# A later block of products moved ahead of a small one, one product moved in the last pair, two sums turned in the first

## The chip, the cores and the metric

The kernel runs on the eight cores of one Trainium2 chip, each with its own share of the tokens and the same program. The metric is the time of one launch in microseconds on the device, that of the slowest core. A core works with five engines: TensorE (PE) for matmuls, VectorE (DVE), ScalarE (ACT), GpSimd (POOL) and SyncE (SP), which issues DMAs. Each engine runs its own instructions in the order of the program and waits for the others through semaphores.

## What is computed

One layer of a diffusion backbone over 32 prompt sequences of 256 tokens and four latent sequences of 1024 tokens, width 1024, hidden width 2816. The layer is a SwiGLU feed-forward part, a mixer with two branches (retention in both directions, and a spatial gating in chunks of 128 tokens), and a second SwiGLU part; each part is wrapped in RMS norms with modulation. The parts that the change touches are the spatial gating and the second feed-forward part:

```python
u = jax.nn.gelu(u)
vsn = (vsn * g_sg.astype(jnp.float32) + b_sg.astype(jnp.float32)).astype(h.dtype)
vsn = vsn.reshape(B, n, CHUNK, N_SG_GROUPS, SG_GROUP)
sp = jnp.einsum('gij,bnjgc->bnigc', w_sp, vsn) + b_sp.T[:, :, None]
sg_out = (u * sp.reshape(B, L, SG_WIDTH)) @ w_sg_br
y = (gate_r * ret_out + gate_s * sg_out) @ w_out
x = x + 0.5 * mo(8) * _rms(_swiglu(hh, w_ffn2_in, w_ffn2_out), g_norm[5])
```

## The kernel before

Each core has 1536 tokens as 12 chunks of 128. Chunks 0 to 7 are the first group (G = 0, two tiles of 512 tokens), chunks 8 to 11 the second group (G = 1, one tile). Weights stream as 512 KB slots through twelve buffers (sb_W0 to sb_W11); POOL issues their DMAs in order as TensorE frees a buffer. The sequence of the program is written out by hand in `order`: it calls `on(step, ...)` in one sequence, and each engine's program takes from it the steps that it knows. Within one step the order of an engine's instructions is that of its own function.

**The spatial gating of a group.** For each chunk, step `vs` makes 32 matmuls; ScalarE applies a gelu, VectorE takes mean and variance, POOL the power, and VectorE writes the normalised chunk vn (`vn`, L1748). A u block (`u`) is eight matmuls of 128x512 for 128 features, with a gelu on ScalarE into one of three buffers (`tring`, sb_tmp). A spatial product (`sp`) is four matmuls of 128x128, one for each chunk of the tile, into one bank; VectorE reads it with L1759 and multiplies it by the u block with L1762 (called su e for feature block e). So the fourth matmul of a second group's `sp` needs chunk 11's vn, and L1762 of block e frees the buffer for the u block e + 3. The banks of u and sp come from a ring of eight. Before the first `sp` of the second group stand the u blocks 0, 1 and 2; then sp and u alternate, and the last three sp have no u block between them. Behind the last sp begins the step `gates`: eight matmuls gr, eight gs, eight ret and eight sg for each feature block. The sg product reads all eight su, so it waits for the last, su 7.

**The second feed-forward output.** Two chunks are taken plainly, the other ten as five pairs n = 0 to 4 (`yp`). A pair is a two by two block product done in seven products of eleven matmuls of 128x512, numbered 1 to 7; three banks X, Y, Z hold the sums. Products 1, 6, 7 and 4 go one onto another into X, 5 and 3 into Y, 2 into Z. Between two products into X, ScalarE copies the bank out (L1153), and the next product waits for that copy. VectorE adds a bank onto a copy: yc12 (bank Y onto half of t1, needs product 3), yc22 (bank X onto r5, needs product 7), yc11 (bank Z onto the other half of t1, needs product 2), all at L1513. Product 4 goes onto bank X behind that and waits for yc22. In even pairs t1 is sb_t1 and r5 is sb_MT, in odd pairs sb_U and sb_Sfbf. ScalarE then squares the three results (L1159), POOL makes the two scales (L1853, L1856), and VectorE scales and adds to the residual (L1525 to L1536; in the last pair, `yp_last`, L1549 and L1554). SP stores the rows.

TensorE's order is 1, 2, 5, 6, 3, 7 in pair 0; 1, fourth of pair 0, 5, 6, 3, 7, 2, 4 in pair 1; 1, 5, 6, 3, 7, 2, 4 in pairs 2 and 3; 1, 2, 5, 6, 7, 3, 4 in pair 4. In pair 0 VectorE sums yc12, yc22, yc11, and ScalarE squares in that order too.

Of the kernel before, what the change touches and what calls it, by code (L numbers as in the profile page):

```python
# [135 lines left out]
def chunks(G):  # L136
    return range(0, 8) if G == 0 else range(8, 12)


def tiles(G):  # L140
    return (0, 1) if G == 0 else (2,)
# [6 lines left out]
PAIRS = (12 - PLAIN) // 2  # L148


def rows_of(n):

    return PLAIN + 2 * n, PLAIN + 2 * n + 1


def steps7(L):
    return 2 * (NJ - FIRST7[L])
# [11 lines left out]
def order(on):  # L169
# [115 lines left out]
    for G in range(2):  # L285
        first, last = chunks(G)[0], chunks(G)[-1]
        blocks = [(e, t) for e in range(8) for t in tiles(G)]
        for i in range(first, last + 4):
            if first + (G == 0) <= i <= last:
                on("q", G, i)  # L290
            if first <= i - 2 <= last:
                on("o", G, i - 2)
            if i == last + 3:
                on("vs", G, first + 1)
                on("u", G, *blocks[0])
            if first <= i - 1 <= last:
                on("kq", G, i - 1)
                on("uf", G, i - 1)
                on("qd", G, i - 1)
            for j, t in FILL.get(i, ()) if G else ():  # L300
                on("hid", 2, j, t)
            if first <= i - 3:
                on("rgT", G, i - 3)
            if first <= i - 2 <= last:
                on("norm", G, i - 2)
            if first <= i - 1 <= last:
                on("sc", G, i - 1)
            if first + (G == 0) <= i <= last:
                on("qa", G, i)
            if first + (G == 0) <= i - 1 <= last:  # L310
                on("g", G, i - 1)
            if first <= i - 2 <= last:
                on("rg", G, i - 2)
            if i == last + 2:
                on("vs", G, first)
        on("vn", G, first)
        for i, c in enumerate(chunks(G)[2:]):
            on("vs", G, c)
            if c == last:
                on("u", G, *blocks[1])  # L320
                on("u", G, *blocks[2])
            on("vn", G, c - 1)
        on("vn", G, last)
        for i, (e, t) in enumerate(blocks):
            on("sp", G, e, t)
            if G == 0 and i in (4, 10):
                on("ada", 5 if i == 4 else 6)
            if G == 0 and i in (6, 8, 10):
                on("gsum", (i - 6) // 2)
            if i + 3 < len(blocks):  # L330
                on("u", G, *blocks[i + 3])
        on("ring", G)
        for e in range(8):
            for t in tiles(G) if G or e == 0 else ():
                on("gates", G, e, t)
            if G == 0 and e:
                on("gates7", e)
            if G == 0 and e == 2:
                on("ada", 7)
            if G == 0 and e in (0, 4):  # L340
                on("mt", 6 if e == 0 else 7)
        if G == 0:
            for c in range(8):
                on("W", 0, c)
                if c >= 2:
                    on("sq", 2, c - 2)
                    on("pre", 2, c - 2)
                on("post", 1, c)
                if c >= 3:
                    on("T", 2, c - 3)  # L350
                if c == 7:
                    for q in range(4):
                        on("mod", 2, 0, q)
                if c == 2:
                    on("K", 1, 11)
            on("sq", 2, 6)
            on("pre", 2, 6)
            on("K", 1, 10)
            on("T", 2, 5)
            on("sq", 2, 7)  # L360
            on("pre", 2, 7)
            on("UB", 11)
            on("K", 1, 9)
            on("T", 2, 6)
            on("UB", 10)
            on("T", 2, 7)
            for q in range(4):
                on("mod", 2, 1, q)
            on("hid", 2, 0, 0)
            on("K", 1, 8)  # L370
            on("UB", 9)
            on("hid", 2, 1, 0)
            on("UB", 8)
# [39 lines left out]
def build_program():  # L413
# [20 lines left out]
    with es:  # L434
# [101 lines left out]
        def by64(ap):  # L536
            return ap.rearrange("p (a q) -> p a q", q=64)

        def t1_(n, half=None):

            rows = slice(0, 16) if half is None else slice(8 * half, 8 * half + 8)
            buf = hidden.bitcast(F32)[:, 0:16, 0:64] if n % 2 else by64(t1[:])
            return buf[:, rows, :]

        def r5_(n):
            return (MT[:], Sf32)[n % 2]
# [114 lines left out]
        def pe_prog(pe):  # L661
            held = []

            def W(name):
                return Wt[slots.at(name) % NSLOT]

            def mm(out, lhsT, rhs, start, stop, *names, again=False):
                ins = pe.matmul(out, lhsT=lhsT, rhs=rhs, start=start, stop=stop, skip_group_check=again)  # L668
                if names:
                    ins.then_inc(*m.up("pe_sum", *names))  # L670
# [185 lines left out]
            def yp(n):  # L856

                ca, cb = rows_of(n)

                def H(cidx, fh):  # L860
                    return lambda k: hidden[:, 11 * fh + k, cidx * 128:(cidx + 1) * 128]

                def B(q):
                    return lambda k: W(("w2", 2, k))[:, q * 512:(q + 1) * 512]

                def S(i):
                    return lambda k: hsum_(n, i)[:, k, :]

                def Tb(i):
                    return lambda k: bsum_(i, k)  # L870

                def product(bank, before, left, right, ready, start, *names):
                    for k in range(11):
                        for x in m.need("pe", *before, ("w", ("w2", 2, k)), *ready(k)):
                            pe.wait_ge(*x)
                        mm(ps[:, bank, :], left(k), right(k), start and k == 0, k == 10, *(names if k == 10 else []), again=not start)

                x0 = (0, 5)[n % 2]
                bx, fx = banks.give(x0, 1, ("yX", n), ("y_read", 2, cb))
                bz, fz = banks.give((1, 6)[n % 2], 1, ("yZ", n), ("yc11", n))  # L880
                by, fy = banks.give((4, 7)[n % 2], 1, ("yY", n), ("yc12", n))
                hl = [("hlo", 2, steps7(2) - 1), ("hhi", 2, steps7(2) - 1)]

                def fourth(i):
                    product(banks.at(("yX", i)), (), H(rows_of(i)[1], 1), Tb(4), lambda k: [("bt", 4, k), ("yc22", i)], False, ("yP4", i))

                second = lambda: product(bz, fz, H(ca, 1), B(2), lambda k: hl, True, ("yP2", n))
                product(bx, fx, H(ca, 0), B(0), lambda k: hl, True, ("yP1", n))
                if n == 1:
                    fourth(0)  # L890
                if n in (0, PAIRS - 1):
                    second()
                product(by, fy, S(1), Tb(1), lambda k: [("hs", n, 1), ("bt", 1, k)], True, ("yP5", n))
                product(bx, (), S(2), Tb(2), lambda k: [("hs", n, 2), ("bt", 2, k), ("yr1", n)], False, ("yP6", n))
                third = lambda: product(by, (), S(4), B(3), lambda k: [("hs", n, 4), ("yr5", n)], False, ("yP3", n))
                if n < PAIRS - 1:
                    third()
                product(bx, (), H(cb, 0), Tb(3), lambda k: [("hs", n, 3), ("bt", 3, k), ("yr2", n)], False, ("yP7", n))
                if n == PAIRS - 1:
                    third()  # L900
                elif n:
                    second()
                if n:
                    fourth(n)
# [410 lines left out]
        def dve_prog(v):  # L1315
# [185 lines left out]
            def yp(n):  # L1501
                ca, cb = rows_of(n)
                X, Y, Z = (ps[:, banks.at((nm, n)), :] for nm in ("yX", "yY", "yZ"))
# [6 lines left out]
                def add(out, src, done, *ready):  # L1510
                    for w in m.need("dve", *ready):
                        v.wait_ge(*w)
                    v.tensor_tensor(out=out, in0=out, in1=src, op=ALU.add).then_inc(*m.up("dve_tile", (done, n)))  # L1513

                if n == PAIRS - 1:
                    yp_last(n, add)
                    return
                add(t1_(n, 1), by64(Y), "yc12", ("yP3", n), ("yr2", n))
                add(r5_(n), X, "yc22", ("yP7", n), ("yr5", n))
                add(t1_(n, 0), by64(Z), "yc11", ("yP2", n), ("yr1", n))  # L1520
                if n == 0:
                    hs34(1)
# [715 lines left out]
```

## Time and profile before

| | us |
|---|---|
| median of 3 runs | 1192.26 |
| lowest and highest | 1191.94, 1192.79 |
| the profiled execution, its own time | 1193.46 |
| span of its slowest core (core 7), first to last instruction | 1191.6 |
| spans of all cores | 1189.3 to 1191.6 |
| TensorE busy on core 7 | 1129.8 (95%) |
| VectorE, ScalarE, POOL busy | 717.5, 480.4, 318.8 |

The rows below come from that one execution. Times in them are microseconds from the start of the span of the core that is shown. In a timeline the first number is the start, the second the length from there to the end of the last instruction of the row, and what stands in brackets at the end is the idle time ahead of the row and the instruction that ended it. Ends of matmuls are modelled, so lengths of TensorE's rows overlap a little; the distance of two starts is the better measure.

### The profile page before, as it was taken

The numbers are of one execution on the slowest core, as the hardware profiler recorded it, in microseconds if no ns is written. First come the engines' busy times: TensorE is split into PE (matmuls) and PEld (weight loads), VectorE is DVE, ScalarE is ACT, GpSimd is POOL, SyncE is SP. The second block draws the span as 40 slices with busy tenths as digits, with TensorE's granted clock in tenths as the row PEclk, the third lists the DMA queues.
The fourth block names the chain that finished last, engine by engine and source line by source line (L and its number), as shares of the span: only waits on it lengthen the run. The fifth ranks groups of instructions, "written<-read, shape, count | busy, mean of one in ns | idle before, by whom it ended". The sixth has DMA issues, their size and how long they took to land.

```text
span 1191.6 us, 19659 instructions; the slowest of 8 cores (1189.3 to 1191.6 us)
## 1 busy us (share of the span) xinstructions
PE 1129.8 (95%) x6482; PEld 582.1 (49%) x6482; DVE 717.5 (60%) x1302; ACT 480.4 (40%) x890; POOL 318.8 (27%) x469
## 2 busy tenths in 40 slices
PE   1599999999999989999999999999999999999996
PEld 1344566654444545545444444554444466664442
DVE  0237777762343889868555476656235467776864
ACT  1444544441322537842233264472124245451222
POOL 3211344321113024422323242322112224330122
PEclk9999999999999999999999999999999999999999
DMA  9997966844339872439997579699998848443342
GB/s 174 193 217 99 150 96 106 157 69 115 106 107 183 214 130 67 78 65 139 180 169 114 91 204 195 120 146 159 169 174 166 129 67 126 59 66 89 107 142 88
DMA packets 44018, 155.73 MB, mean 131 GB/s; under 512 B 5624, under 2 KB 5904, under 8 KB 43920
## 3 DMA queue, kind: packets, MB, share of 16 engines
q0 software_dynamic: 27312, 97.66, 53.4%
q1 hardware_dynamic: 14880, 50.53, 14.5%
q10 hardware_dynamic: 1728, 6.29, 1.4%
q8 instruction: 54, 0.88, 0.3%
q14 instruction: 44, 0.36, 0.1%
HBM read 226.93 MB, written 25.19 MB: 212 GB/s over the span
## 4 chain that ended last, share of the span: by engine, by line
PE 85%; DMA 4%; DVE 4%; ACT 2%; issue 2%; POOL 1%; DVEq 0%; ACTq 0%; SPq 0%; POOLq 0%
PE ps L668 84%; DMA sb_W<-w_all 2%; DMA sb_U<-x_in 2%; PE ps L767 1%; ACT sb_U L1232 0%; DVE sb_Sa L1667 0%; ACT sb_xn L1251 0%; DVE sb_hT L1430 0%; PE ps L946 0%; ACT sb_U L1261 0%; PE ps L982 0%; DVE sb_W L1477 0%; DVE sb_U L1720 0%; DVE sb_Sb L1667 0%; POOL sb_W L1845 0%
## 5 line engine op out<-in xcount | busy, mean ns | idle before, releaser
L668 PE MATMUL ps<-sb_hT,sb_W 128*128 128x512 bf16 (+1 forms) x1828 | 382.3, 360 | 5.4 <-DMA sb_W<-w_all 5.1
L668 PEld LDWEIGHTS ps<-sb_hT,sb_W 128*128 128x128 bf16 x1828 | 177.0, 98 | 177.3 <-issue 15.0
L668 PE MATMUL ps<-sb_W,sb_U 128*128 128x512 bf16 x918 | 202.9, 379 | 0.2 <-DVE sb_t L1439 0.2
L668 PE MATMUL ps<-sb_W,sb_hT 128*128 128x512 bf16 x768 | 171.1, 379 | 1.0 <-DVE sb_U L1453 0.7
L1845 POOL DMA_DIRECT2D sb_W<-w_all x186 | 103.5, 562 | 256.2 <-PE ps L668 238.1
L668 PEld LDWEIGHTS ps<-sb_W,sb_U 128*128 128x128 bf16 x918 | 89.3, 98 | 105.5 <-issue 0.4
L668 PEld LDWEIGHTS ps<-sb_W,sb_hT 128*128 128x128 bf16 x768 | 74.0, 98 | 86.2 <-issue 2.6
L668 PE MATMUL ps<-sb_U,sb_W 128*128 128x512 bf16 (+1 forms) x532 | 116.1, 367 | 0.0
L1853 POOL TENSOR_SCALAR sb_ssq<-sb_ssq 128x1 f32<-128x1 f32 x72 | 22.8, 317 | 283.9 <-ACT sb_junk L1141 111.6
L1904 POOL TENSOR_TENSOR sb_W<-sb_W 128x512 bf16<-128x512 bf16 x30 | 41.3, 1375 | 162.5 <-DVE sb_xn L1587 81.9
L668 PEld LDWEIGHTS ps<-sb_U,sb_W 128*128 128x128 bf16 x532 | 52.0, 98 | 56.6
L1189 ACT ACTIVATE sb_tmp<-ps 128x384 f32<-128x384 f32 x60 | 29.5, 491 | 107.7 <-PE ps L668 53.8
L1141 ACT ACTIVATE sb_junk<-ps 128x1024 bf16<-128x1024 f32 x26 | 26.6, 1024 | 111.3 <-PE ps L668 111.3
L1439 DVE SCALAR_TENSOR_TENSOR sb_t<-ps,sb_ssq,sb_RG 128x1024 f32<-128x1024 f32 x17 | 21.8, 1284 | 71.7 <-POOL sb_ssq L1856 71.7
L668 PE MATMUL ps<-sb_U 128*128 128x256 bf16 (+2 forms) x296 | 50.2, 284 | 6.8 <-ACT sb_U L1232 4.2
L1453 DVE TENSOR_TENSOR sb_U<-sb_tmp,ps 128x512 bf16<-128x512 f32 x42 | 28.6, 683 | 42.2 <-PE ps L668 34.5
L1605 DVE TENSOR_TENSOR sb_U<-sb_tmp,ps 128x384 bf16<-128x384 f32 x60 | 32.9, 549 | 30.6 <-PE ps L668 30.6
L668 PE MATMUL ps<-sb_hT,sb_U 128*128 128x384 bf16 (+1 forms) x225 | 49.3, 351 | 0.8 <-ACT sb_t L1153 0.8
L1613 DVE TENSOR_TENSOR sb_tmp<-sb_tmp,ps 128x384 f32<-128x384 f32 x60 | 33.2, 554 | 27.2 <-PE ps L668 23.5
L1856 POOL TENSOR_TENSOR sb_ssq<-sb_ssq,sb_cols 128x1 f32<-128x1 f32 x72 | 46.6, 647 | 10.8 <-POOL sb_ssq L1853 0.2
L1176 ACT ACTIVATE sb_tmp<-ps 128x512 f32<-128x512 f32 x42 | 24.8, 596 | 56.1 <-PE ps L668 31.3
L1134 ACT ACTIVATE sb_hT<-ps 128x1024 bf16<-128x1024 bf16 x36 | 36.5, 1019 | 25.7 <-PE ps L767 25.7
(269 smaller groups left out, 1602.6 us busy)
## 6 DMA issues: line engine op xcount, KB each, us to landing
sb_W<-w_all POOLq DMA_DIRECT2D x186, 512.0 KB, 12.5
xs<-sb_xb SPq DMA_DIRECT2D x24, 512.0 KB, 4.1
sb_xb<-xs SPq DMA_DIRECT2D x24, 512.0 KB, 5.5
sb_U<-x_in SPq DMA_DIRECT2D x12, 512.0 KB, 18.9
sb_xb<-x_in SPq DMA_DIRECT2D x12, 512.0 KB, 5.8
y_out<-sb_xb SPq DMA_DIRECT2D x11, 512.0 KB, 3.9
st_out<-sb_Sb ACTq DMA_DIRECT2D x6, 512.0 KB, 10.1
st_out<-sb_Sa ACTq DMA_DIRECT2D x5, 512.0 KB, 7.9
```

The lines of the kernel that those rows point to most:

```text
L668: ins = pe.matmul(out, lhsT=lhsT, rhs=rhs, start=start, stop=stop, skip_group_check=again)
L1134: a.activation(out=hT[:, :, cidx * 128:(cidx + 1) * 128], in_=src.rearrange("p (k q) -> p k q", q=128), func=AF.Copy).then_inc(*m.up("act_ ...
L1141: a.activation(out=two(junk[:]), in_=pair(b), func=AF.Square, scale=1.0 / 32, accum_out=ssq[:, n:n + 1]).then_inc(*m.up("act_tile", ("post ...
L1176: a.activation(out=tmp3[:, i, :], in_=ps[:, banks.at(("a_ps", L, j, t)), :], func=AF.Silu).then_inc(*m.up("act_tile", ("silu", L, j, t)))
L1189: a.activation(out=held7["r1"][n % 2], in_=x, func=AF.Copy).then_inc(*m.up("act_tile", ("r1", L, n)))
L1453: v.tensor_tensor(out=hidden[:, j, t * 512:(t + 1) * 512], in0=tmp3[:, i, :], in1=ps[:, banks.at(("b_ps", L, j, t)), :], op=ALU.mult).then ...
L1605: v.tensor_tensor(out=hidden[:, j, 768 * p:768 * p + 384], in0=held7["r1"][n % 2], in1=ps[:, banks.at(("X", L, n)), 0:384], op=ALU.mult).t ...
L1613: v.tensor_tensor(out=r1, in0=r1, in1=ps[:, banks.at(("Z", L, n)), 0:384], op=ALU.add).then_inc(*m.up("dve_tile", ("c11", L, n)))
L1845: g.dma_start(out=Wt[i % NSLOT][:], in_=w_all[WIDX[key]]).then_inc(*m.up(f"w{i % NSLOT}", ("w", name), step=16))
L1853: g.tensor_scalar(out=col, in0=ssq[:, n:n + 1], scalar1=EPS, scalar2=more, op0=ALU.add, op1=ALU.add).then_inc(*m.up("pool_tile", ("eps", n)))
L1856: g.tensor_tensor(out=col, in0=col, in1=half[:, 0:1], op=ALU.pow).then_inc(*m.up("pool_tile", done))
L1904: g.tensor_tensor(out=A21, in0=A11, in1=A21, op=ALU.subtract).then_inc(*m.up("pool_tile", ("ssum", L, j, 2)))
```

## The change

Three edits, all of them order.

1. In `order`, for G = 1 the u block 3 is issued ahead of the first `sp`, and behind each sp comes u block i + 4 in place of i + 3.
2. In TensorE's `yp`, for the last pair the second product moves from ahead of the fifth to between the sixth and the seventh.
3. In VectorE's `yp`, for pair 0 the sum yc12 moves from ahead of yc22 to behind it.

```diff
         on("vn", G, last)
+        if G:
+            on("u", G, *blocks[3])
         for i, (e, t) in enumerate(blocks):
             on("sp", G, e, t)
...
-            if i + 3 < len(blocks):
-                on("u", G, *blocks[i + 3])
+            if i + 3 + G < len(blocks):
+                on("u", G, *blocks[i + 3 + G])
...
-                if n in (0, PAIRS - 1):
+                if n == 0:
                     second()
...
                 if n < PAIRS - 1:
                     third()
+                else:
+                    second()
                 product(bx, (), H(cb, 0), Tb(3), lambda k: [("hs", n, 3), ("bt", 3, k), ("yr2", n)], False, ("yP7", n))
...
-                add(t1_(n, 1), by64(Y), "yc12", ("yP3", n), ("yr2", n))
+                if n:
+                    add(t1_(n, 1), by64(Y), "yc12", ("yP3", n), ("yr2", n))
                 add(r5_(n), X, "yc22", ("yP7", n), ("yr5", n))
+                if n == 0:
+                    add(t1_(n, 1), by64(Y), "yc12", ("yP3", n), ("yr2", n))
```

TensorE at the spatial products of the second group, before. The rows with sb_W5, sb_W6, sb_W7 and sb_W8 are u blocks, those with sb_wspT spatial products, sb_W9 holds the weights of gr and gs, sb_W10 those of ret and sg:

```order
L668 MATMUL ps<-sb_hT,sb_W5 128x512 x8
L668 MATMUL ps<-sb_hT,sb_W6 128x512 x8
L668 MATMUL ps<-sb_wspT,sb_U 128x128 x4
L668 MATMUL ps<-sb_hT,sb_W6 128x512 x8
L668 MATMUL ps<-sb_wspT,sb_U 128x128 x4
...
L668 MATMUL ps<-sb_hT,sb_W8 128x512 x8
L668 MATMUL ps<-sb_wspT,sb_U 128x128 x12
L668 MATMUL ps<-sb_hT,sb_W9 128x512 x16
L668 MATMUL ps<-sb_U,sb_W10 128x512 x16
```

The same place after:

```order
L670 MATMUL ps<-sb_hT,sb_W5 128x512 x8
L670 MATMUL ps<-sb_hT,sb_W6 128x512 x16
L670 MATMUL ps<-sb_wspT,sb_U 128x128 x4
L670 MATMUL ps<-sb_hT,sb_W7 128x512 x8
...
L670 MATMUL ps<-sb_hT,sb_W8 128x512 x8
L670 MATMUL ps<-sb_wspT,sb_U 128x128 x16
L670 MATMUL ps<-sb_hT,sb_W9 128x512 x16
L670 MATMUL ps<-sb_U,sb_W10 128x512 x16
```

One u block has moved from behind the first spatial product to ahead of it, and at the end four spatial products stand in a row where three stood. The other engines' rows are the same in both kernels at this place.

TensorE in the last pair, before, from the end of pair 3's fourth product (sb_RA, sb_Sa and sb_Sb hold its operand) to the last matmul. The products are told by their operands: 1 and 2 read sb_W with sb_U, 5 reads sb_W with sb_xn, 6 sb_hT with sb_tmp, 7 sb_hT with sb_U, 3 sb_W with sb_tmp:

```order
L668 MATMUL ps<-sb_W,sb_U 128x512 x22
L668 MATMUL ps<-sb_W,sb_xn 128x512 x11
L668 MATMUL ps<-sb_hT,sb_tmp 128x512 x11
L668 MATMUL ps<-sb_hT,sb_U 128x512 x11
L668 MATMUL ps<-sb_W,sb_tmp 128x512 x11
L668 MATMUL ps<-sb_RA,sb_U 128x512 x4
```

After:

```order
L670 MATMUL ps<-sb_W,sb_U 128x512 x11
L670 MATMUL ps<-sb_W,sb_xn 128x512 x11
L670 MATMUL ps<-sb_hT,sb_tmp 128x512 x11
L670 MATMUL ps<-sb_W,sb_U 128x512 x11
L670 MATMUL ps<-sb_hT,sb_U 128x512 x11
L670 MATMUL ps<-sb_W,sb_tmp 128x512 x11
L670 MATMUL ps<-sb_RA,sb_U 128x512 x4
```

The eleven matmuls of the second product have moved from behind the first to between the sixth and the seventh.

VectorE in pair 0, before; sb_C and sb_W6 take operand sums of pair 1, the rows that read ps are the three sums:

```order
L1490 TENSOR_TENSOR sb_U<-sb_C,sb_U 128x1408
L1513 TENSOR_TENSOR sb_t1<-sb_t1,ps 128x512
L1513 TENSOR_TENSOR sb_MT<-sb_MT,ps 128x512
L1513 TENSOR_TENSOR sb_t1<-sb_t1,ps 128x512
L1498 TENSOR_TENSOR sb_W6<-sb_U 128x1408
```

After:

```order
L1494 TENSOR_TENSOR sb_U<-sb_C,sb_U 128x1408
L1517 TENSOR_TENSOR sb_MT<-sb_MT,ps 128x512
L1517 TENSOR_TENSOR sb_t1<-sb_t1,ps 128x512 x2
L1502 TENSOR_TENSOR sb_W6<-sb_U 128x1408
```

The sum onto sb_MT (yc22) is now the first of the three; nothing else on VectorE has moved.

## Rows read from the trace of the kernel before

**Rows 1.** The cores: span from first to last instruction, mean granted TensorE clock.

```profile
core 4: 1191.4 us, clock 0.997
...
core 7: 1191.6 us, clock 0.997
```

**Rows 2.** TensorE's waits, 700 to 1192: engine, line, releaser, total us, times, longest.

```profile
PE ps L668 <- DVE sb_U L1748: 1.9, 2, 1.2
PE ps L668 <- ACT sb_t L1153: 0.8, 1, 0.8
PE ps L668 <- DVE sb_MT L1513: 0.8, 1, 0.8
```

**Rows 3.** Timeline of TensorE, core 7, second group's spatial products.

```profile
809.11 0.28 PE L668 MATMUL ps<-sb_wspT,sb_U 128*128 128x128 bf16 x2
...
811.54 0.22 PE L668 MATMUL ps<-sb_wspT,sb_U 128*128 128x128 bf16 x1 [1.25 <-DVE sb_U L1748]
...
822.80 0.83 PE L668 MATMUL ps<-sb_wspT,sb_U 128*128 128x128 bf16 x12
823.47 3.62 PE L668 MATMUL ps<-sb_hT,sb_W 128*128 128x512 bf16 x16
826.92 3.62 PE L668 MATMUL ps<-sb_U,sb_W 128*128 128x512 bf16 x16
```

**Rows 4.** Cores 7, 4: stretch, length, TensorE busy, granted clock, DMA share, GB/s.

```profile
811.60:814.30 2.70, 2.70 (x9) 0.62 0.97 133
...
813.30:816.00 2.70, 2.69 (x16) 1.00 0.60 91
```

**Rows 5.** Timeline of TensorE, core 4: the same wait on chunk 11.

```profile
813.04 0.22 PE L668 MATMUL ps<-sb_wspT,sb_U 128*128 128x128 bf16 x1 [1.24 <-DVE sb_U L1748]
```

**Rows 6.** Timeline of VectorE, core 7, the last three spatial products.

```profile
823.29 0.75 DVE L1759 SCALAR_TENSOR_TENSOR sb_t<-ps,sb_cols,sb_C 128x512 f32<-128x512 f32 x1 [0.34 <-PE ps L668]
...
826.35 0.75 DVE L1759 SCALAR_TENSOR_TENSOR sb_t<-ps,sb_cols,sb_C 128x512 f32<-128x512 f32 x1
827.27 0.69 DVE L1762 TENSOR_TENSOR sb_U<-sb_t,sb_tmp 128x512 bf16<-128x512 f32 x1 [0.17 <-DVE sb_t L1759]
```

**Rows 7.** Timeline of TensorE, core 7, last pair: products 5, 6, 7.

```profile
1169.50 2.54 PE L668 MATMUL ps<-sb_W,sb_xn 128*128 128x512 bf16 x11
1171.88 2.54 PE L668 MATMUL ps<-sb_hT,sb_tmp 128*128 128x512 bf16 x11
1175.25 2.53 PE L668 MATMUL ps<-sb_hT,sb_U 128*128 128x512 bf16 x11 [0.84 <-ACT sb_t L1153]
```

**Rows 8.** Timeline of TensorE, core 7: fourth products of pairs 0 and 1.

```profile
1114.88 1.02 PE L668 MATMUL ps<-sb_RA,sb_U 128*128 128x512 bf16 x4 [0.80 <-DVE sb_MT L1513]
...
1126.75 2.54 PE L668 MATMUL ps<-sb_W,sb_U 128*128 128x512 bf16 x11
1129.14 1.02 PE L668 MATMUL ps<-sb_RA,sb_U 128*128 128x512 bf16 x4
```

**Rows 9.** Timeline of VectorE, core 7: pairs 0 and 1, then the last pair.

```profile
1113.46 0.68 DVE L1513 TENSOR_TENSOR sb_t<-sb_t,ps 128x512 f32<-128x512 f32 x1
1114.06 0.68 DVE L1513 TENSOR_TENSOR sb_MT<-sb_MT,ps 128x512 f32<-128x512 f32 x1
...
1117.94 1.28 DVE L1525 SCALAR_TENSOR_TENSOR sb_t<-sb_t,sb_ssq,sb_RG 128x1024 f32<-128x1024 f32 x1 [1.00 <-POOL sb_ssq L1856]
...
1121.14 0.75 DVE L1533 SCALAR_TENSOR_TENSOR sb_qdec<-ps,sb_ssq,sb_RG 128x512 f32<-128x512 f32 x1 [0.52 <-POOL sb_ssq L1856]
...
1128.32 0.68 DVE L1513 TENSOR_TENSOR sb_Sfbf<-sb_Sfbf,ps 128x512 f32<-128x512 f32 x1
...
1177.89 0.69 DVE L1513 TENSOR_TENSOR sb_MT<-sb_MT,ps 128x512 f32<-128x512 f32 x1 [1.31 <-PE ps L668]
1179.63 0.69 DVE L1549 TENSOR_TENSOR sb_MT<-sb_MT,sb_RB 128x512 f32<-128x512 f32 x1 [1.04 <-ACT sb_junk L1159]
```

**Rows 10.** Timeline of ScalarE, core 7: the first square of pair 0.

```profile
1114.29 0.63 ACT L1159 ACTIVATE sb_junk<-sb_t 128x512 bf16<-128x512 f32 x1 [6.63 <-DVE sb_t L1513]
```

## The prediction

> **What bounds the kernel now.** I read the spans of the cores first, then TensorE's waits over the last 490 us, then the timelines of TensorE and VectorE around each wait. TensorE is the bound: in the stretch that the change touches the view has seven entries, and the three largest are the ones the diff aims at: 1.9 us in two waits on VectorE's L1748, 0.8 us on ScalarE's L1153, 0.8 us on VectorE's L1513 [rows 2]. Whatever shortens TensorE's queue there shortens the span, unless another wait takes its place.
>
> The spans need a second look. Core 7 ends at 1191.6 and core 4 at 1191.4 [rows 1], for different reasons. On core 7 the 1.9 us wait is followed by a granted clock of 0.62, that is a mixture of the levels 1.2 and 2.4 GHz [rows 4]; on core 4 the clock stays 1.00 behind the same wait [rows 4]. From the last small product behind the wait to the end core 7 takes 1191.6 − 811.54 = 380.06 us [rows 1, 3] and core 4 takes 1191.4 − 813.04 = 378.36 [rows 1, 5]. The fall of the clock thus costs 1.70 us where it happens; core 4 has no fall but came 1.50 us late to the place. The metric is the slowest core, so both kinds count.
>
> The Trainium skill, page "TensorE: Matmul & The Clock Gate", section "The HAM clock gate", says that throttled is the default, that activity lifts it, and that the loss of one and the same kernel varies from run to run. The two kinds of core above agree with it.
>
> **Part 1: the second group's fourth u block goes ahead of its first spatial product.** Before, the first spatial product starts at 809.11 but its fourth matmul must wait for the last normalised chunk until 811.54, and the fourth u block stands behind it [rows 3]. Eight matmuls of a u block take half of the sixteen from 823.47 to 826.92, 1.73 us [rows 3]. After the change they run from 809.11 to 810.84, inside the wait. The chunk's own chain (ScalarE, VectorE, POOL) isn't touched, so the fourth small matmul still issues at 811.54, and what stood behind it comes 1.73 us sooner.
>
> What is late next: VectorE. The spatial products are read there in two instructions each, and the sg product of the first gates block waits for the last of them, su7. Before, three spatial products stood in a row at the end, at 822.80 [rows 3]; VectorE began on them at 823.29, 0.49 later, needed (826.35 − 823.29) / 2 = 1.53 us for each, and ended the eighth at 827.27 + 0.69 = 827.96 [rows 6]. The sg product was planned for 826.92 + 1.73 = 828.65, so 0.69 us were to spare. After, four stand in a row. Call T the issue of the first of them. su7 ends at T + 0.49 + 3 × 1.53 + (827.96 − 826.35) = T + 6.69; with the 0.14 us that pass from the end of a VectorE result to the matmul that waits for it (0.14 from 1114.06 + 0.68 = 1114.74 to 1114.88 [rows 8, 9]) sg can start at T + 6.83. TensorE wants it at T + 4/3 × (823.47 − 822.80) + 3.45 + 1.73 = T + 6.07. VectorE is free at T, as the spatial products ahead come every 1.95 us (1.73 and 0.22) and take 1.53. So a new wait of 0.76 us appears and part 1 keeps 1.73 − 0.76 = 0.97 us. Bounds: 0.7 (VectorE starts a little later) to 1.73 (the wait is hidden). ScalarE's u gelus need three buffers that VectorE frees; the eighth gelu then starts some 2.2 us behind T, four before su7 asks for it. The eight-bank ring turns by one place; each bank then has a reader done over 1 us ahead.
>
> The clock: the 2.4 us in which TensorE did four small matmuls shrink to a wait of about 0.5 us, and the new one has 0.76. Waits of 0.84 and 0.8 us elsewhere [rows 2] are followed by full speed on this core: the product behind the 0.8 us one, at 1114.88, runs its first four matmuls in 1.02 us, as the one at 1129.14 that waited for nothing long [rows 8]. I therefore take it that the falls go: 1.70 us for each core that had one, nothing for the others. The slowest core's share lies between: nothing where a late core like 4 sets the time, 1.70 where a core with a fall does.
>
> **Part 2: the last pair's second product between sixth and seventh.** Before, the sixth starts at 1171.88 and the seventh at 1175.25, where a product takes 1171.88 − 1169.50 = 2.38 us [rows 7]: 0.99 us lost, as the seventh overwrites what ScalarE must first copy. After, the second product's 2.38 us lie there and cover a turnaround of 0.99. What loses cover: the fifth and sixth come 2.38 us earlier. The sixth waits for a copy behind the first, with the fifth (2.38 us) over it: enough. The operand sums on VectorE are done long before. The second product then ends at 1171.88 + 2.38 = 1174.26, and its sum (yc11) starts 0.26 later, at 1174.52, as 1177.89 stands 0.26 behind 1175.25 + 2.38 [rows 7, 9]. From a sum's start to the multiply behind its square are 1179.63 − 1177.89 = 1.74 us [rows 9], so that multiply stands at 1176.26 and ends 0.6 later, at about 1176.9. The next sum (yc22) is ready for 1177.89 − 0.99 = 1176.90: it fits with nothing to spare, and the tail behind it (ScalarE, POOL, VectorE, store) moves up whole. Gain 0.99; bounds 0.8 and 1.0.
>
> **Part 3: two sums of the first pair turned.** The fourth product of pair 0 waits for the second sum, which runs at 1114.06; in first place it runs at 1113.46, 0.60 us sooner [rows 9], and so does the product. But the 0.60 is given back one pair later. The fourth product of pair 1 needs that pair's yc22, which ends at 1128.32 + 0.68 = 1129.00, and starts at 1129.14 [rows 8, 9]: already at the 0.14 us of a result just in time. That sum ends a row of VectorE work without a gap from 1121.14 on, in front of which the scaling of 1117.94 waits for POOL, and that for the three squares of ScalarE, which begin at 1114.29 behind the yc12 sum [rows 9, 10]. yc12 is now 0.60 later, hence the squares, hence 1117.94 becomes 1118.54; its two instructions last until 1121.14 (1121.14 − 0.52 − 1117.94 = 2.68, so 1121.2). The unbroken row starts when it did, within 0.1 us, and TensorE meets it again at about 1129.1 to 1129.2. Net 0; bounds −0.1 and +0.6.
>
> **The sum.** On a core without a fall 0.97 + 0.99 + 0 = 1.96 us, on one with a fall 3.66. On the profiled execution: core 7 to 1187.9, core 4 to 1191.4 − 1.96 = 1189.4, which becomes the slowest, so 2.2 us off the span of 1191.6. The execution took 1193.46, 1.86 over its span, while the median of the runs shown is 1192.26. Which core was slowest in those I can't see. In the same stretch five of eight cores have less than full clock in this execution (core 7's row [rows 4] stands for the five), and core 4 is the only one that is late by over 1.2 us, so the slowest core was more often one with a fall: I take 3.0 us, between 2.2 and 3.66. 1192.26 − 3.0 = 1189.3.
>
> **The rivals.**
> Chances in brackets.
> - Forecast [0.50]: falls gone, 0.76 us wait before sg, part 3 nil. 1188.6 to 1190.3.
> - Less is given back [0.18]: VectorE's four products go faster than the row of three did, or pair 1 keeps the 0.60. For it: both rest on margins of a few tenths. Against: the spacing of 1.53 is measured. 1189.3 − 0.76 − 0.6 = 1187.9.
> - The clock still falls [0.21] on the slowest core behind the sg wait: 1.96 − 1.70, or only 1.96 if it had fallen before. 1190.3 to 1192.0. For it: full speed held behind 0.8 us once in each place, but here 0.5 and 0.76 us lie within 15 us.
> - The other side [0.04]: half clock behind all three short waits (before the last small matmul, before sg, before pair 1's fourth product), 1.70 each. With one the sum is still a gain of 0.3, from the second on it is a loss; with three −1.96 + 5.10 = +3.1: 1195.4.
> - The cores' lateness at the start hides all of it [0.07]: a core late by 3 us more than core 4 here. 1190 to 1192.3.
>
> The skill's section, taken by its own rule (activity keeps the clock up), speaks for the forecast; that it leaves the moment to chance is what the third case is for. The numbers above rest on the rows alone.
>
> **How the numbers follow.** A change of 0.2% is 2.4 us, about what a measurement of this kernel can tell from none: under 1189.9 counts as faster. Of the forecast's 0.50 some 0.36 lie there, all of the second case's 0.18, some 0.04 of the others: 0.58. Slower by that much: the 0.04. The rest, 0.38, is within. The range takes the forecast, the second case and the upper part of the third: 1187.6 to 1191.2.
>
> **What would show it.** Timeline after: no wait over 0.6 us at the first spatial product; a wait of about 0.76 us on VectorE's second spatial instruction at the first sg product; granted clock 1.00 on all cores from 809 to 817; the last pair's products 2.38 us apart without a gap; the wait of pair 0's fourth product at 0.3 us in place of 0.8, and a new one of some 0.6 us at pair 1's. Wrong if the sg wait is missing, if pair 1's fourth product follows at once, or if clocks under 1.00 remain.

## The result, and the profile after

The changed kernel takes 1189.61 us in the median of its runs, against 1192.37 for the kernel before in the same comparison: 2.76 us less, ratio 0.9976 with a 95% interval of 0.9966 to 0.9986. These two medians are over all thirteen runs of each kernel, while every ratio, and every median further below, leaves out the runs in which the cores of a die showed a lower mean clock and took far longer: without them the two are 1189.55 and 1192.36.

The spans of its profiled execution. Core 5 is the slowest; the execution took 1189.14 us, 1.84 over the span.

```profile
core 2: 1186.0 us, clock 0.998
...
core 5: 1187.3 us, clock 0.998
```

TensorE's waits of the changed kernel from 700 us on, core 5 (as in rows 2; L1769 was L1762, L1755 was L1748, L1517 was L1513).

```profile
PE ps L670 <- DVE sb_Sfbf L1517: 1.1, 1, 1.1
...
PE ps L670 <- DVE sb_U L1769: 0.6, 1, 0.6
...
PE ps L670 <- DVE sb_U L1755: 0.4, 1, 0.4
...
PE ps L670 <- DVE sb_MT L1517: 0.2, 1, 0.2
```

All three entries of rows 2 have shrunk: 1.9 to 0.4, 0.8 on ScalarE to nothing, 0.8 on sb_MT to 0.2. Two are new: 0.6 on L1769 (the sg product) and 1.1 on sb_Sfbf (the fourth product of pair 1).

The second group's spatial products, TensorE's timeline on core 5, answering to rows 3:

```profile
809.42 0.33 PE L670 MATMUL ps<-sb_wspT,sb_U 128*128 128x128 bf16 x3
810.12 0.22 PE L670 MATMUL ps<-sb_wspT,sb_U 128*128 128x128 bf16 x1 [0.37 <-DVE sb_U L1755]
810.34 1.89 PE L670 MATMUL ps<-sb_hT,sb_W 128*128 128x512 bf16 x8
...
817.91 1.06 PE L670 MATMUL ps<-sb_wspT,sb_U 128*128 128x128 bf16 x16
818.80 3.62 PE L670 MATMUL ps<-sb_hT,sb_W 128*128 128x512 bf16 x16
822.26 1.89 PE L670 MATMUL ps<-sb_U,sb_W 128*128 128x512 bf16 x8
824.75 1.46 PE L670 MATMUL ps<-sb_U,sb_W 128*128 128x512 bf16 x6 [0.60 <-DVE sb_U L1769]
```

Three of the first product's four matmuls now go at once, and only the last one waits, 0.37 us. The sg product starts 824.75 − 822.26 = 2.49 us behind ret, where 1.73 is due: 0.76 us late. VectorE ends su7 just ahead of it (timeline of VectorE, core 5, as in rows 6):

```profile
818.40 0.75 DVE L1766 SCALAR_TENSOR_TENSOR sb_t<-ps,sb_cols,sb_C 128x512 f32<-128x512 f32 x1 [0.33 <-PE ps L670]
...
823.91 0.69 DVE L1769 TENSOR_TENSOR sb_U<-sb_t,sb_tmp 128x512 bf16<-128x512 f32 x1 [0.17 <-DVE sb_t L1766]
```

The stretch behind the wait on core 5, with the columns of rows 4 (here all engines are listed before the clock); the clock is 1.00, where core 7 of before had 0.62:

```profile
810.10:812.80 2.70, 2.68 (x16) 1.40 (x17) 1.69 (x3) 0.60 (x1) 2.11 (x4) 1.00 0.41 71
```

The last pair, answering to rows 7, products 6, 2, 7 and 3 of core 5:

```profile
1166.20 2.54 PE L670 MATMUL ps<-sb_hT,sb_tmp 128*128 128x512 bf16 x11
1168.57 2.54 PE L670 MATMUL ps<-sb_W,sb_U 128*128 128x512 bf16 x11
1170.95 2.54 PE L670 MATMUL ps<-sb_hT,sb_U 128*128 128x512 bf16 x11
1173.32 2.54 PE L670 MATMUL ps<-sb_W,sb_tmp 128*128 128x512 bf16 x11
```

They stand 2.37 to 2.38 us apart, without a gap. VectorE on the same core, with the multiply behind the first sum and the sum yc22 that follows it:

```profile
1173.02 0.69 DVE L1556 TENSOR_TENSOR sb_t<-sb_t,sb_RB 128x512 f32<-128x512 f32 x1 [1.04 <-ACT sb_junk L1163]
1173.63 0.68 DVE L1517 TENSOR_TENSOR sb_MT<-sb_MT,ps 128x512 f32<-128x512 f32 x1
```

The first two pairs, answering to rows 8:

```profile
1107.64 2.54 PE L670 MATMUL ps<-sb_W,sb_U 128*128 128x512 bf16 x11
1110.38 1.02 PE L670 MATMUL ps<-sb_RA,sb_U 128*128 128x512 bf16 x4 [0.20 <-DVE sb_MT L1517]
...
1122.25 2.54 PE L670 MATMUL ps<-sb_W,sb_U 128*128 128x512 bf16 x11
1125.84 1.02 PE L670 MATMUL ps<-sb_RA,sb_U 128*128 128x512 bf16 x4 [1.05 <-DVE sb_Sfbf L1517]
```

Pair 0's fourth product is now 1110.38 − 1107.64 − 2.38 = 0.36 us late. Pair 1's, which was on time, is 1125.84 − 1122.25 − 2.38 = 1.21 us late.

**One measure for every core.** What a core has behind it when it comes to the spatial gating varies by some 2 us, as much as the whole effect: the small matmul that waits for chunk 11 starts at 810.94 on core 1 of the kernel before and at 813.04 on core 4. But the time from that matmul to the end of the span, which is the span less its start, doesn't vary so. In the kernel before it is 378.36 to 378.44 us on the three cores that kept their clock, and 380.03 to 380.14 on the five that didn't. In the changed kernel it is 377.12 to 377.22 on all eight. I call it the tail of a core and use it in all runs below. So a core without a fall gained 1.22 us and one with a fall 2.90; the launch gained 2.76, which fits a kernel before whose slowest core nearly always had a fall. Runs without a trace don't show the fall itself; e5 below, which takes away nothing but the falls, bears it out.

### The profile page after: what moved, and what is told of

Same layout as the page of the kernel before. It is cut to its first block, busy times and chain, and to the rows that moved or that the text cites. A ratio compares the mean times of both kernels' runs of the same rounds, so it can differ in the third digit from the quotient of the medians.

```text
span 1187.3 us, 19657 instructions; the slowest of 8 cores (1186.0 to 1187.3 us)
## 1 busy us (share of the span) xinstructions
PE 1128.9 (95%) x6482; PEld 581.8 (49%) x6482; DVE 717.2 (60%) x1302; ACT 480.2 (40%) x890; POOL 319.2 (27%) x469
## 4 chain that ended last, share of the span: by engine, by line
PE 84%; DVE 5%; DMA 4%; issue 3%; ACT 2%; POOL 1%; DVEq 0%; SPq 0%; ACTq 0%; POOLq 0%
PE ps L670 82%; DMA sb_W<-w_all 2%; DMA sb_U<-x_in 2%; PE ps L769 1%; DVE sb_Sa L1674 0%; ACT sb_U L1236 0%; ACT sb_xn L1255 0%; DVE sb_hT L1434 0%; PE ps L950 0%; ACT sb_junk L1163 0%; POOL sb_ssq L1863 0%; DVE sb_Sb L1674 0%; PE ps L986 0%; DVE sb_W L1481 0%; POOL sb_ssq L1860 0%
```

## The experiments

Each kernel was timed beside the kernel before, and the ratio is to that one; the times are medians. The tails are those of the eight cores of the profiled execution, rounded to 0.1.

| run | us | ratio to before (95%) | tails, us |
|---|---|---|---|
| before | 1192.4 | | 378.4 (3 cores), 380.1 (5) |
| the change | 1189.6 | 0.9976 (0.9966 to 0.9986) | 377.2 (8) |
| e1 part 1 alone | 1189.9 | 0.9979 (0.9970 to 0.9989) | 377.6 (8) |
| e2 part 2 alone | 1191.5 | 0.9992 (0.9981 to 1.0002) | 377.4 (7), 379.1 (1) |
| e3 part 3 alone | 1193.3 | 1.0006 (0.9997 to 1.0015) | 379.0 (5), 380.7 (3) |
| e4 parts 1 and 2 | 1189.0 | 0.9972 (0.9960 to 0.9983) | 376.6 (8) |
| e5 before, wait filled | 1190.7 | 0.9987 (0.9978 to 0.9996) | 378.4 (8) |
| e6 e4, sg later | 1188.6 | 0.9969 (0.9958 to 0.9980) | 375.8 (8) |
| e7 e4, sums turned in two pairs | 1188.5 | 0.9969 (0.9958 to 0.9981) | 376.0 (8) |
| e8 e6 and e7 together | 1187.8 | 0.9963 (0.9949 to 0.9976) | 375.2 (8) |
| e9 change, scales first | 1189.9 | 0.9980 (0.9970 to 0.9990) | 377.6 to 377.7 (8) |
| e10 change, squares turned | 1188.9 | 0.9972 (0.9960 to 0.9983) | 376.6 (8) |

**The three parts apart.** e1, e2 and e3 each carry one of the three edits of the diff, e4 the first two.

> Part 1 alone. Theory: two terms add up. In the changed kernel the stretch from the last small matmul behind chunk 11 to the first product of pair 1 is 297.52 us on core 5 (1107.64 - 810.12), against 298.33 on core 1 of before (1109.27 - 810.94), which had no fall of the clock: 0.8 us from the moved block, less the new wait. The clock adds 1.70 on each core that had a fall, and the slowest core nearly always had one: 2.5 us less than before, 1189.9. The granted clock is 1.00 behind the wait on all cores, and the first sg product waits 0.6 us for VectorE's second spatial instruction. Rival (the clock does not matter for the slowest core): 0.8 us less, 1191.6.

> Part 2 alone. Theory: the 0.99 us ahead of the last pair's seventh product go, and the tail moves up whole: 1.0 us less, 1191.4, products 2.38 us apart. Rival (the tail's VectorE row becomes late, since one sum and one multiply move into it): 0.0 to 0.5 us less, and the last store starts less than 0.99 us sooner behind the pair's first product.

> Part 3 alone. Theory from the changed kernel's trace: the fourth product of pair 0 starts 0.60 us sooner behind the seventh, the fourth product of pair 1 starts 1.2 us later than due, so the whole is 0.6 us slower, 1193.0. Rival (what the prediction said): no change, 1192.4.

> Parts 1 and 2 without part 3. Theory: 0.6 us faster than the whole change, 2.8 + 0.6 = 3.4 us less than before, 1189.0; pair 1's fourth product has no wait and pair 0's waits 0.8 us again. Rival (part 3 costs nothing, pair 1's wait stands in for another): the same 1189.6 as with it.

The tails separate the parts to a tenth. Part 1 takes 378.40 to 377.6, 0.8 us, and with it every core has the shorter tail: the 1.70 us of the fall are gone too. The time falls by 2.4 to 2.5 us, as its theory said. Part 2 takes 0.99 us off (378.4 to 377.41) and leaves the fall where it happens: core 7 of that run has a tail of 379.12, 1.7 more than the other seven. So both rivals fall. Part 3 alone adds 0.61 us (378.4 to 379.0, and 380.1 to 380.7). e4 is the change without it, 376.57 against 377.18 in tails and 1189.0 against 1189.6 in time: the same 0.6 the other way round. The launch of e3 is some 0.7 to 1.0 us up, a little more than its tails. The intervals of e2 and e3 by themselves still hold 1; for both the tails settle the sign, and for part 3 e4 does too.

Core 7 and core 5 of e2 show the two kinds side by side in one execution. TensorE's timeline, core 7; the rows are the last small matmul of the first spatial product and the u block and spatial product behind it.

```profile
808.98 0.22 PE L668 MATMUL ps<-sb_wspT,sb_U 128*128 128x128 bf16 x1 [1.24 <-DVE sb_U L1750]
809.04 2.91 PE L668 MATMUL ps<-sb_hT,sb_W 128*128 128x512 bf16 x8
811.74 0.63 PE L668 MATMUL ps<-sb_wspT,sb_U 128*128 128x128 bf16 x4
```

The same on core 5:

```profile
810.75 0.22 PE L668 MATMUL ps<-sb_wspT,sb_U 128*128 128x128 bf16 x1 [1.24 <-DVE sb_U L1750]
810.81 1.89 PE L668 MATMUL ps<-sb_hT,sb_W 128*128 128x512 bf16 x8
812.53 0.39 PE L668 MATMUL ps<-sb_wspT,sb_U 128*128 128x128 bf16 x4
```

The wait ahead is equal to 0.01 us. Behind it the same eight matmuls take 2.70 us on core 7 and 1.72 on core 5.

**Is it the clock?** e5 is the kernel before with the fourth u block computed once more, ahead of the first spatial product. Nothing is taken off TensorE's path.

```diff
         on("vn", G, last)
+        if G:
+            on("udummy", G, *blocks[3])
         for i, (e, t) in enumerate(blocks):
...
+            def udummy(G, e, t):
+                b = (banks.i + 1) % 8
+                for k in range(8):
+                    w = W(("u", G, e // 2))
...
+                    mm(ps[:, b, :], w[:, k * 256 + (e % 2) * 128:k * 256 + (e % 2) * 128 + 128], hT[:, k, t * 512:(t + 1) * 512], k == 0, k == 7)
...
```

> The kernel before, with the fourth u block's eight matmuls run once more ahead of the second group's first spatial product, into the bank that the same block writes again later; the extra result is thrown away and the order of everything else is as before. Theory (the clock): no work is taken off the path, the wait for chunk 11 ends when it did, but TensorE is busy in it, the clock stays at 1.00 and the slowest core loses the 1.70 us of the fall: 1190.8. A core without a fall before gains nothing: from the last small matmul behind chunk 11 to the end stay 378.4 us. Rival (the gain of part 1 is the moved block): no change, 1192.4.

The theory holds in both its numbers. TensorE's timeline on core 3:

```profile
805.64 4.26 PE L670 MATMUL ps<-sb_hT,sb_W 128*128 128x512 bf16 x19
809.74 0.33 PE L670 MATMUL ps<-sb_wspT,sb_U 128*128 128x128 bf16 x3
810.45 0.22 PE L670 MATMUL ps<-sb_wspT,sb_U 128*128 128x128 bf16 x1 [0.37 <-DVE sb_U L1758]
810.50 1.89 PE L670 MATMUL ps<-sb_hT,sb_W 128*128 128x512 bf16 x8
```

All eight tails are 378.35 to 378.46, those of the cores of before that had kept their clock, and the time is 1190.7, 1.5 us under the kernel before that was timed beside it. Chance doesn't explain the missing falls: in the three traces where the wait is left open (before, e2, e3) 9 of 24 cores have one, in the nine where it is filled none of 72. Eight matmuls whose result nobody reads make the kernel faster, by the part of the gain that is the clock's. The Trainium skill, page "TensorE: Matmul & The Clock Gate", section "The HAM clock gate", says that activity is what lifts the throttle; these runs agree, with no fall on any of e5's eight cores.

**The wait of sg.** e6 is e4 with the first gates block's sg product of the second group moved behind the second block's gr product, on TensorE alone.

```diff
                 feat(("gr_ps", e, t), b, before, ("gt", G, e), 0, hx, [], False)
+                if G and e == 1:
+                    b, before = banks.take(("sg_ps", 0, t), ("m_s", 0, t))
+                    feat(("sg_ps", 0, t), b, before, ("br", G, 0), 128, lambda k: su_[G][:, k, gt], [("su", 7, t)], True)
...
-                b, before = banks.take(("sg_ps", e, t), ("m_s", e, t))
+                if not (G and e == 0):
+                    b, before = banks.take(("sg_ps", e, t), ("m_s", e, t))
```

> Parts 1 and 2, and the first gates block's sg product of the second group behind the next block's gr product (TensorE alone). Theory (VectorE's four spatial products end 0.76 us after TensorE is ready for sg): the wait goes, eight matmuls of 1.73 us cover it: 0.76 us less than parts 1 and 2, 1188.3. Rival (the wait is taken up later, by ScalarE's or VectorE's work on the gates): 1189.0.

TensorE on core 5: ret, gr of the next block, sg.

```profile
822.91 1.89 PE L670 MATMUL ps<-sb_U,sb_W 128*128 128x512 bf16 x8
824.64 1.89 PE L670 MATMUL ps<-sb_hT,sb_W 128*128 128x512 bf16 x8
826.37 1.89 PE L670 MATMUL ps<-sb_U,sb_W 128*128 128x512 bf16 x8
```

They stand 1.73 us apart. The tails go from 376.57 to 375.84, 0.73 us, all of the wait but 0.03. The time goes down by 0.4, a few tenths short of it; that is less than the cores differ in what lies ahead of the tail.

**Why part 3 loses.** Three runs take it apart. e10 is the change with ScalarE's squares of pair 0 in the order of the sums; e7 is e4 with the two sums turned in pairs 0 and 1, and the squares with them. (In e7 the new condition of the squares is `n < 2`, and the sum yc12 stands ahead of yc22 only for `n > 1` and behind it for `n < 2`.)

```diff
-                for sq_ in (square11, square22, square12) if last else (square12, square22, square11):
+                for sq_ in (square11, square22, square12) if last else (square22, square12, square11) if n == 0 else (square12, square22, square11):
```

> The changed kernel with ScalarE's squares of pair 0 in the order of the sums (of the second sum first). Theory (part 3's loss is the 0.60 us by which the squares start later): the first square starts 0.60 us sooner, with it the first row's scale and VectorE's row, and pair 1's fourth product waits 0.6 us in place of 1.2: 0.6 us less than the changed kernel, 1189.0. Rival (the loss has another cause): 1189.6.

> Parts 1 and 2, and the sums turned in pairs 0 and 1 both, with ScalarE's squares of these pairs in the same order (of the second sum first). Theory (part 3 lost because POOL's and VectorE's row behind the first sum moved 0.60 us back, and pair 1's fourth product had nothing to spare): the first row's scale comes no later, pair 1's second sum comes 0.60 us sooner, both fourth products start 0.60 us sooner: 0.6 us less than parts 1 and 2, 1188.4, 1.2 less than the whole change. Rival (the sums' order is not what the fourth product of pair 1 waits for): 1189.0 to 1189.6.

The fourth product of pair 1 in e10 with the product ahead, TensorE's timeline, core 5:

```profile
1122.22 2.54 PE L670 MATMUL ps<-sb_W,sb_U 128*128 128x512 bf16 x11
1125.22 1.02 PE L670 MATMUL ps<-sb_RA,sb_U 128*128 128x512 bf16 x4 [0.46 <-DVE sb_Sfbf L1517]
```

The same in e7:

```profile
1122.59 2.54 PE L670 MATMUL ps<-sb_W,sb_U 128*128 128x512 bf16 x11
1124.99 1.02 PE L670 MATMUL ps<-sb_RA,sb_U 128*128 128x512 bf16 x4
```

With the squares turned the product is 0.62 us late in place of 1.21, and the tail is 376.56, as without part 3: a wait of 0.6 and net nothing, the two numbers that the prediction gave part 3 with the squares late. So the whole loss of 0.61 comes from the squares, which began 0.60 later. With pair 1's sums turned as well it is on time (0.02), and the tail is 375.98: only now the 0.6 us of pair 0 is kept.

The prediction had seen the squares come later and had still expected no loss, because it let VectorE's row start straight behind the first row's scaling. e9 asks what stands between them: VectorE's scaling of the first row of pair 0 also waits for the second row's scale.

```diff
-                for w in m.need("dve", ("post_rstd", 2, ca), ("RG", 2, ca // 8)):
+                for w in m.need("dve", ("post_rstd", 2, ca), *([("post_rstd", 2, cb)] if n == 0 else []), ("RG", 2, ca // 8)):
```

> The changed kernel, where in pair 0 VectorE's scaling of the first row also waits for POOL's scale of the second row, so that VectorE rests while POOL makes it. In the changed kernel (core 5) POOL's two instructions for the second row last 1.37 and 1.58 us, the first beginning with VectorE's 1114.63 and the second beside VectorE's 1116.08, and VectorE's next instruction starts 0.52 us behind the end of the latter, as in every pair. Theory (POOL's small instructions stand still while VectorE's beside them run): with VectorE at rest they last 0.30 and 0.56 us, as those for the first row do. VectorE's row then starts about 1.1 us later than now but without the 0.52: pair 1's fourth product 0.6 us later, 1190.2. Rival (the second scale is slow by itself): they last 1.4 and 1.6 us again, and the whole is 2.6 us slower, 1192.2.

POOL's timeline in the changed kernel, core 5: two instructions for the first row's scale, two for the second's.

```profile
1113.52 0.30 POOL L1860 TENSOR_SCALAR sb_ssq<-sb_ssq 128x1 f32<-128x1 f32 x1 [16.82 <-ACT sb_junk L1163]
1113.96 0.56 POOL L1863 TENSOR_TENSOR sb_ssq<-sb_ssq,sb_cols 128x1 f32<-128x1 f32 x1
1114.63 1.37 POOL L1860 TENSOR_SCALAR sb_ssq<-sb_ssq 128x1 f32<-128x1 f32 x1
1116.14 1.58 POOL L1863 TENSOR_TENSOR sb_ssq<-sb_ssq,sb_cols 128x1 f32<-128x1 f32 x1
```

The same in e9:

```profile
1113.71 0.30 POOL L1860 TENSOR_SCALAR sb_ssq<-sb_ssq 128x1 f32<-128x1 f32 x1
1114.16 0.56 POOL L1863 TENSOR_TENSOR sb_ssq<-sb_ssq,sb_cols 128x1 f32<-128x1 f32 x1
```

And VectorE in the changed kernel beside POOL's second pair: scaling and adding of the first row, and the first instruction of the second row.

```profile
1114.63 1.28 DVE L1532 SCALAR_TENSOR_TENSOR sb_t<-sb_t,sb_ssq,sb_RG 128x1024 f32<-128x1024 f32 x1 [1.59 <-POOL sb_ssq L1863]
1116.08 1.23 DVE L1535 TENSOR_TENSOR sb_xb<-sb_xb,sb_t 128x1024 f32<-128x1024 f32 x1 [0.17 <-DVE sb_t L1532]
1117.83 0.75 DVE L1540 SCALAR_TENSOR_TENSOR sb_qdec<-ps,sb_ssq,sb_RG 128x512 f32<-128x512 f32 x1 [0.52 <-POOL sb_ssq L1863]
```

VectorE in e9, the scaling of the first row and the first instruction of the second row:

```profile
1114.83 1.28 DVE L1532 SCALAR_TENSOR_TENSOR sb_t<-sb_t,sb_ssq,sb_RG 128x1024 f32<-128x1024 f32 x1 [2.70 <-POOL sb_ssq L1863]
...
1117.43 0.74 DVE L1540 SCALAR_TENSOR_TENSOR sb_qdec<-ps,sb_ssq,sb_RG 128x512 f32<-128x512 f32 x1
```

The theory stands: with VectorE at rest the same two instructions last 0.30 and 0.56 us, and the second row starts without the wait. In the changed kernel the first ends 0.09 behind VectorE's first instruction (1116.00 and 1115.91), the second 0.41 behind its second (1117.72 and 1117.31). They are over only when VectorE's are. So in pair 0 the second row starts 0.52 us behind the first row's addition, in the change and e10 as in the kernel before, e4 and e7, and all of the second row moves with the first. The expectation's "as in every pair" goes too far: in pairs 2 and 3 it is 0.52 again, but in pair 1 of the kernel before 0.87 (VectorE, core 7, 1135.80). There too POOL ends 0.42 behind VectorE's addition; what adds the other 0.35 wasn't looked at. The Trainium skill, page "SBUF — State Buffer", section "Who interferes with whom", says that a VectorE instruction with two inputs in SBUF contends with a GpSimd instruction that reads SBUF, and that the ports they share are an exclusive lock; both of VectorE's are of that kind, and the traces agree. e9 itself is slower by 0.47 us in tails and 0.3 in time, where 0.6 was expected: VectorE's first row begins 1.09 us later behind the small matmul for chunk 11 (1114.83 − 809.23 against 1114.63 − 810.12) and gives back 0.60 of that by the second row.

**A kernel that beats both.** e8 joins the edits of e6 and e7.

> Parts 1 and 2 with both edits of the two runs before this one. Theory: the two gains add up, 1189.0 - 0.76 - 0.6 = 1187.7, which is 1.9 us under the changed kernel. Rival: one of the two finds another wait, 1188.3 to 1189.0.

1187.8 us, ratio 0.9963 to before, and tails of 375.20 to 375.26: 3.2 us under a core of before that kept its clock, 4.9 under one that didn't, 1.95 under the changed kernel. The two gains of 0.73 and 0.59 add up in the tails (376.57 − 375.22 = 1.35).

## Why the prediction was right in its total, and where a step missed

The time forecast was 1189.3, the measured one is 1189.61, inside the range, and faster was the likeliest sign. That the total is so close is partly luck, as two errors of some 0.6 us cancelled: the clock's term for the launch was taken too small, and part 3, put at nothing, cost 0.61. By its own steps:

- **Part 1, the moved block and the new wait.** Predicted 1.73 less 0.76. The wait is 0.76 to the hundredth (2.49 − 1.73), and its cause is the one named: e6 takes it away by order alone. The net was to be 0.97 and is 0.83 in tails (e2 against e4, 377.41 − 376.57 = 0.84). The missing 0.14 is seen where the next u block starts 0.22 us behind the last small matmul (810.12 to 810.34), while e5, whose next block is the fourth, has 0.05 there (810.45 to 810.50): 0.17 more. With the 0.73 that e6 gives the wait, 1.73 − 0.73 − 0.17 = 0.83. What makes the 0.17 wasn't tried.
- **The clock.** Predicted 1.70 for a core with a fall, nothing for the others. Measured: all cores of e1, e4, e5 and of the change are without a fall, and e5 shows the 1.7 us alone. But the term for the launch was mis-sized: 3.0 us in all, between 1.96 and 3.66, took some 1.04 of the 1.70. The launch got nearly the whole of it, 1.5 us in e5. The low side of the mixture was built on core 4, a single late core of a single execution.
- **Part 2.** Predicted 0.99, measured 0.99. The seam named as tight held: VectorE's yc22 of the last pair starts at 1173.63, right behind the multiply of 1173.02, and the tail moves up whole.
- **Part 3 is the step that failed.** Predicted: net nothing, at worst −0.1. Measured: a loss of 0.61. The 0.60 gained at pair 0's fourth product is there (0.36 us late where it was 0.95), and the place where it is given back, pair 1's fourth product, was named. Its price was wrong: 1.21 us of wait, not 0.6. The working let the 0.52 us ahead of 1121.14 vanish, as if POOL's scale were ready and only VectorE's own row were due. It isn't idle time to be used up but POOL standing behind VectorE's instructions, as e9 shows, so the row started 0.61 us late. With TensorE there 0.59 us sooner, the two make up the 1.21.
- **The rivals.** That less is given back fell: both waits came. That the clock still falls did not come on any of the eight cores, behind the short waits ahead of sg and of pair 1's fourth product either, and so the slower side didn't come. That the cores' lateness hides the gain (1190 to 1192.3) didn't come either.

With what the runs show, the sum for a core without a fall is 0.84 + 0.99 − 0.61 = 1.22, and with a fall 2.92; the forecast had 1.96 and 3.66. The launch was forecast at 3.0 and measured 2.76.

## What to carry to other kernels

Idle time in front of an instruction is slack only if what ends it is done early; where it keeps its length though the work ahead of it has moved (0.52 us in pair 0 of five kernels here), look for a lock or a chain behind it, and let the two move together in the estimate. A wait of TensorE costs more than its length when the clock falls behind it (here 1.70 us more), so what fills a wait can gain though it removes nothing, as the useless product of e5 did. And measure a change from a point inside the kernel to its end, core by core: here that told 0.1 us apart where whole runs differ by 1.

## What the runs showed that was not expected

- A VectorE instruction of 1.2 us stretches a POOL instruction of 0.30 us on single columns to 1.37, and one of 0.56 to 1.58.
- The same wait, equal to 0.01 us, was followed by a fall of the clock on five of eight cores in one execution, on one of eight in e2 and on three of eight in e3. What decides on which, no run here shows.
- Eight matmuls more, with their result thrown away, took 1.70 us off each core that would have had a fall, and 1.5 off the launch.
